# A decayed causal attention layer whose scores and weighed sums are taken as three rounded products each

## The edit

Scores and weighing become three rounded products each, except the first block of scores (128 by 128), which stays float32. ScalarE makes the high parts and VectorE the low parts: of queries and keys after they have been scaled in their PSUM bank, of the turned probabilities as they leave PSUM, and of the values when they are stored (`Oh`, `Ol` now hold them). The turning of the probabilities moves from after the key block (block 1) to its middle, after four of its eight chunks, and ScalarE copies the turned probabilities ahead of its weight rounding of block 1. The loads of `rcos` and `rsin` move to a later point, because their place in SBUF is now shared. New semaphores are declared, and the value phase waits for `v_low` where it waited for `v_kept[0]`.

```diff
@@ -173,16 +173,24 @@
             probs = sb("probs", [P, 1280], F32, one)
+            with ExitStack() as halves:
+                probs_high = sb("probs_high", [P, 1280], F32R, halves)
             probsT = sb("probsT", [P, 1280], F32, one)
-            z = [sb(f"z{e}", [P, S], F32, one) for e in range(2)]
-            gate = [sb(f"gate{e}", [P, S], F32, one) for e in range(2)]
+            z0, gate0 = sb("z0", [P, S], F32, one), sb("gate0", [P, S], F32, one)
+            with ExitStack() as halves:
+                k_low = sb("k_low", [P, S], F32R, halves)
+            z1 = sb("z1", [P, S], F32, one)
+            with ExitStack() as halves:
+                probs_low = sb("probs_low", [P, 1280], F32R, halves)
+            gate1 = sb("gate1", [P, S], F32, one)
+            rcos = sb("rcos", [P, S], F32, one)
+            rsin = sb("rsin", [P, S], F32, one)
+            z, gate = (z0, z1), (gate0, gate1)
             with ExitStack() as squared:
...
             decay = [sb(f"decay{e}", [P, S], F32, one) for e in range(2)]
-            rcos = sb("rcos", [P, S], F32, one)
-            rsin = sb("rsin", [P, S], F32, one)
             mean_r = sb("mean_r", [P, P], F32R, one)
@@ -190,6 +198,7 @@
+        q_high, k_high, q_low = r_high[0], r_high[1], r_low[1]
         qm, km = z[1][:, :], vT[:, NMEM:2 * NMEM]
@@ -439,6 +450,11 @@
             return values[:, 4 * group:4 * group + 4, j * P:(j + 1) * P]
+        def split_values(group, j):
+            at = slice(4 * group, 4 * group + 4), slice(j * P, (j + 1) * P)
+            return Oh[:, at[0], at[1]], Ol[:, at[0], at[1]]
@@ -593,6 +607,9 @@
             turns("mem0")
+            pool.wait_ge(pv_done, HEADS)
+            pool.dma_start(rcos[:], t["c_cos"]).then_inc(in_rope, 16)
+            pool.dma_start(rsin[:], t["c_sin"]).then_inc(in_rope, 16)
             turns("wo0")
@@ -753,7 +770,9 @@
                     for j in range(NT):
-                        ins = f(probsT[:, TRI[j]:TRI[j] + S - j * P], A[j][:, 0:S - j * P], ACT.Copy)
+                        ins = f(probs_high[:, TRI[j]:TRI[j] + S - j * P], A[j][:, 0:S - j * P], ACT.Copy)
+                        if j < NT - 1:
+                            ins.then_inc(p_high, 1)
                 else:
@@ -771,6 +790,17 @@
+            def high_of(i, b):
+                if i == 0:
+                    act.wait_ge(evac, PH["fox"].g(0, b) + 1)
+                    f((q_high, k_high)[b][:], (q, k)[b][:], ACT.Copy).then_inc(qk_high_made, 1)
+                    return
+                src = proj[PH["fox"].bank(b, i)]
+                act.wait_ge(qk_scaled, 2 * (i - 1) + b + 1)
+                f((q, k)[b][:, 0:P], src[:, 0:P], ACT.Copy)
+                f((q_high, k_high)[b][:], src[:], ACT.Copy).then_inc(qk_high_made, 1)
             def softmax_turn(name, i, u, before):
@@ -778,8 +808,10 @@
                     exps(u - 1, FOXW, FOXAT)
+                    high_of(i, 0)
+                    copy_probsT(u - 1, before)
                     split(name, i, 1, i)
-                    copy_probsT(u - 1, before)
+                    high_of(i, 1)
                     split(name, i, 2, i)
@@ -837,7 +869,8 @@
                         act.wait_ge(w_used, PH["val" + str(L)].n(0, 4 * group + 3) + 1)
-                    f(kept_values(group, j), v_banks[L][group][j][:].rearrange("p (h n) -> p h n", h=4), ACT.Identity,
+                    to = kept_values(group, j) if L else split_values(group, j)[0]
+                    f(to, v_banks[L][group][j][:].rearrange("p (h n) -> p h n", h=4), ACT.Identity,
                       scale=(x_roots, v_roots)[L][:, j:j + 1]).then_inc(v_kept[L], 1)
@@ -848,6 +881,9 @@
                             mem_high(c)
+                    if L == 0 and b == 2:
+                        high_of(0, 0)
+                        high_of(0, 1)
                 keep_values(L, 2)
@@ -1292,6 +1328,37 @@
+            def low_of(i, b):
+                dve.wait_ge(qk_high_made, 2 * i + b + 1)
+                src = proj[PH["fox"].bank(b, i)] if i else (q, k)[b]
+                ins = tt((q_low, k_low)[b][:], src[:], (q_high, k_high)[b][:].bitcast(F32), ALU.subtract)
+                ins.then_inc(evac if i else qk_low_made, 1)
+            def low_values(group):
+                for j in range(NT):
+                    high, low = split_values(group, j)
+                    dve.wait_ge(v_kept[0], NT * group + j + 1)
+                    stt(low, v_banks[0][group][j][:].rearrange("p (h n) -> p h n", h=4), x_roots[:, j:j + 1],
+                        high.bitcast(F32), ALU.mult, ALU.subtract).then_inc(v_low, 1)
+            def low_probs(u):
+                for j in range(NT):
+                    if j < NT - 1:
+                        dve.wait_ge(p_high, (NT - 1) * u + j + 1)
+                    else:
+                        dve.wait_ge(probs_out, u + 1)
+                    at = slice(TRI[j], TRI[j] + S - j * P)
+                    ins = tt(probs_low[:, at], A[j][:, 0:S - j * P], probs_high[:, at].bitcast(F32), ALU.subtract)
+                ins.then_inc(p_low, 1)
+            low_of(0, 0)
+            low_of(0, 1)
+            for group in range(GROUPS):
+                low_values(group)
             def softmax(u, widths, at):
@@ -1358,9 +1425,14 @@
                 if name == "fox":
-                    stt(q[:], proj[ph.bank(0, i)][:], SCALE, rms[:], ALU.mult, ALU.mult).then_inc(evac, 1)
+                    x = proj[ph.bank(0, i)][:]
+                    stt(x, x, SCALE, rms[:], ALU.mult, ALU.mult).then_inc(qk_scaled, 1)
+                    low_of(i, 0)
+                    low_probs(u - 1)
                     arrived(name, i, 1)
-                    tt(k[:], proj[ph.bank(1, i)][:], rms[:], ALU.mult).then_inc(evac, 1)
+                    x = proj[ph.bank(1, i)][:]
+                    tt(x, x, rms[:], ALU.mult).then_inc(qk_scaled, 1)
+                    low_of(i, 1)
                     head_out(u - 1, head)
@@ -1374,6 +1446,8 @@
                     head_out(u - 1, head)
+                if late:
+                    low_probs(u - 1)
                 arrived(name, i, 3)
@@ -1943,11 +2017,17 @@
-                pe.wait_ge(evac, PH["fox"].g(u, 1) + 1)
-                since(pe, probs_out, u)
-                for i in range(NT):
-                    w = P * (i + 1)
-                    mm(A[i][:, 0:w], q[:, i * P:(i + 1) * P], k[:, 0:w], start=True, stop=True).then_inc(scores, 1)
+                if u:
+                    pe.wait_ge(evac, PH["fox"].g(u, 1) + 1)
+                else:
+                    pe.wait_ge(qk_low_made, 2)
+                since(pe, p_low, u)
+                mm(A[0][:, 0:P], q[:, 0:P], k[:, 0:P], start=True, stop=True).then_inc(scores, 1)
+                for i in range(1, NT):
+                    to, at, w = A[i][:, 0:P * (i + 1)], slice(i * P, (i + 1) * P), P * (i + 1)
+                    mm(to, q_high[:, at], k_high[:, 0:w], start=True, stop=False)
+                    mm(to, q_high[:, at], k_low[:, 0:w], start=False, stop=False)
+                    mm(to, q_low[:, at], k_high[:, 0:w], start=False, stop=True).then_inc(scores, 1)
@@ -1973,15 +2053,19 @@
             def weigh_values(u, kind):
-                pe.wait_ge(probs_out, u + 1)
-                if kind == "mem":
+                if kind == "fox":
+                    pe.wait_ge(p_low, u + 1)
+                else:
+                    pe.wait_ge(probs_out, u + 1)
                     pe.wait_ge(v_out, u - HEADS + 1)
...
                     for j in range(NT):
-                        ins = mm(PV[:, j * P:S], values[:, u, j * P:(j + 1) * P], probsT[:, TRI[j]:TRI[j] + S - j * P],
-                                 start=(j == 0), stop=(j == NT - 1))
+                        to, of, at = PV[:, j * P:S], slice(j * P, (j + 1) * P), slice(TRI[j], TRI[j] + S - j * P)
+                        mm(to, Oh[:, u, of], probs_high[:, at], start=(j == 0), stop=False)
+                        mm(to, Oh[:, u, of], probs_low[:, at], start=False, stop=False)
+                        ins = mm(to, Ol[:, u, of], probs_high[:, at], start=False, stop=(j == NT - 1))
                 else:
@@ -2001,10 +2085,9 @@
                     if i == 1:
-                        pe.wait_ge(v_kept[0], HEADS)
+                        pe.wait_ge(v_low, HEADS)
                     products(name, i, 0, 0, H, par=i)
-                    products(name, i, 1, 1, H, par=i)
-                    turn_probs(u - 1, before)
+                    products(name, i, 1, 1, H, par=i, each=lambda c: turn_probs(u - 1, before) if c == 4 else None)
                     products(name, i, 2, 2, H, par=i, each=lambda c: weigh_values(u - 1, before) if c == 4 else None)
```

More of the change, by code:

```diff
@@ L300, in build @@
         turned, probs_out, pv_done, o_done = sem("turned"), sem("probs_out"), sem("pv_done"), sem("o_done")
+        qk_high_made, qk_low_made, p_high, p_low, v_low = (sem(x) for x in ("qk_high_made", "qk_low_made", "p_high", "p_low", "v_low"))
+        qk_scaled = sem("qk_scaled")
```

(6 more changed lines are left out.)

## The computation

```python
log_f = jax.nn.log_sigmoid(f_logit + b_f)
c = jnp.cumsum(log_f, axis=1).transpose(0, 2, 1)
...
def block(args):
    qi, ci, st = args                       # 128 queries of one block
    qpos = st + jnp.arange(BLOCK_Q)
    s = jnp.einsum('bhqd,bhkd->bhqk', qi, k) * scale
    s = s + ci[..., None] - c[:, :, None, :]
    s = jnp.where(key_pos[None, :] <= qpos[:, None], s, NEG)
    p = jax.nn.softmax(s, axis=-1)
    return jnp.einsum('bhqk,bhkd->bhqd', p, v)
```

## Where the time went without the edit

| what | before |
|---|---|
| time, median of 3 (lowest to highest) | 1863.04 us (1862.6 to 1863.34) |
| the profiled execution's own time | 1866.32 us |
| its span in the profile | 1864.3 us |
| granted TensorE clock, mean | 0.995 of full speed |
| busy share of TensorE's matmuls, VectorE, ScalarE, GpSimd | 98%, 45%, 39%, 42% |
| share of TensorE in the chain that ended last | 94% |
| TensorE's scores (L1950) and weighing (L1983), share of that chain | 1% and 1% |
| one VectorE operation of 128x512 out of PSUM (L1337), mean | 692 ns |

### Its profile

The page is one execution under the profiler, slowest core; times in us unless marked ns, Lnnn a source line. Parts: engine busy times, 40 slices in busy tenths (PEclk is TensorE's granted clock), DMA queues, the critical chain, the costliest instruction groups (busy, mean ns, idle before and its releaser), DMA issues.

```text
span 1864.3 us, 23620 instructions
## 1 busy us (share of the span) xinstructions
PE 1832.3 (98%) x8424; PEld 1498.0 (80%) x8424; DVE 847.5 (45%) x1494; ACT 734.5 (39%) x1159; POOL 787.5 (42%) x376
## 2 busy tenths in 40 slices
PE   8999999999999999999999999997999899999998
PEld 6877777888888777887888888886888678888887
DVE  5023334443110555543259989946333464455202
ACT  5333333333233565533343243346333364444313
POOL 4443444343444333443444444352444454444442
PEclk9999999999999999999999999998999999999999
DMA  5333333333323323333333433331233323333332
GB/s 169 111 88 91 90 80 79 97 90 90 102 90 107 97 80 91 90 91 90 102 90 101 99 95 83 82 74 51 87 100 102 91 77 92 91 101 92 112 95 97
DMA packets 294605, 174.20 MB, mean 93 GB/s; under 512 B 16400, under 2 KB 282152, under 8 KB 294528
## 3 DMA queue, kind: packets, MB, share of 16 engines
q1 hardware_dynamic: 281408, 165.10, 31.4%
q0 software_dynamic: 2448, 7.93, 1.7%
q10 hardware_dynamic: 10672, 0.14, 0.3%
HBM read 170.95 MB, written 2.20 MB: 93 GB/s over the span
## 4 chain that ended last, share of the span: by engine, by line
PE 94%; DVE 2%; ACT 2%; DMA 1%; issue 0%; POOL 0%; ACTq 0%; DVEq 0%; SPq 0%; POOLq 0%
PE proj L1858 23%; PE proj L1860 23%; PE proj L1859 22%; PE A L1950 1%; PE PV L1983 1%; PE A L2108 1%; PE A L2109 1%; PE A L2110 1%; PE A L2390 1%; PE A L2388 1%; PE A L2389 1%; PE PV L1987 1%; DMA wraw<-w_in 1%; PE A L1956 1%; PE A L1966 1%; PE A L2046 1%
## 5 line engine op out<-in xcount | busy, mean ns | idle before, releaser
L536 POOL TENSOR_TENSOR wlo<-wraw,whi 128x1024 fp32r<-128x1024 f32 (+1 forms) x305 | 724.4, 2378 | 1005.5 <-ACT whi L670 1003.4
L670 ACT ACTIVATE whi<-wraw 128x1024 fp32r<-128x1024 f32 (+1 forms) x304 | 318.5, 1048 | 777.0 <-DMA wraw<-w_in 177.6
L1858 PE MATMUL proj<-Hh,whi 128*128 128x512 f32 x1448 | 581.2, 401 | 0.5 <-DVE uv L1794 0.3
L1860 PE MATMUL proj<-Hh,wlo 128*128 128x512 f32 x1448 | 565.5, 391 | 0.0
L1859 PE MATMUL proj<-Hl,whi 128*128 128x512 f32 x1448 | 564.9, 390 | 0.0
L1858 PEld LDWEIGHTS proj<-Hh,whi 128*128 128x128 f32 x1448 | 272.6, 188 | 61.6 <-issue 4.3
L1859 PEld LDWEIGHTS proj<-Hl,whi 128*128 128x128 f32 x1448 | 272.5, 188 | 59.4 <-issue 5.0
L1860 PEld LDWEIGHTS proj<-Hh,wlo 128*128 128x128 f32 x1448 | 272.2, 188 | 57.9
L1541 DVE SCALAR_TENSOR_TENSOR A<-cin,dwT,A 128x512 f32<-128x512 f32 x232 | 175.1, 755 | 6.8
L1858 PE MATMUL proj<-Oh,whi 128*128 128x512 f32 x256 | 101.1, 395 | 0.7 <-DVE Ol L1341 0.7
L1860 PE MATMUL proj<-Oh,wlo 128*128 128x512 f32 x256 | 99.7, 389 | 0.0
(11 more groups left out here) (436 smaller groups left out, 2799.1 us busy)
## 6 DMA issues: line engine op xcount, KB each, us to landing
wraw<-w_in SPq DMA_DIRECT2D x68, 512.0 KB, 3.8
wraw<-fox_w_in SPq DMA_DIRECT2D x57, 512.0 KB, 3.8
wraw<-ret_w_in SPq DMA_DIRECT2D x44, 512.0 KB, 3.8
wraw<-w_up SPq DMA_DIRECT2D x44, 512.0 KB, 3.9
wraw<-w_out SPq DMA_DIRECT2D x40, 512.0 KB, 4.0
wraw<-w_down SPq DMA_DIRECT2D x22, 512.0 KB, 3.6
wraw<-w_mem_kv SPq DMA_DIRECT2D x16, 512.0 KB, 4.0
wraw<-conv_pw_w SPq DMA_DIRECT2D x8, 512.0 KB, 3.9
```

What stands on the lines that cost most here:

```text
L536: pool.tensor_tensor(wlo[s][:, 0:r, :], wraw[s][:, 0:r, :], whi[s][:, 0:r, :].bitcast(F32), ALU.subtract).then_inc(w_lo, 1)
L670: f(whi[s][:, 0:r, :], wraw[s][:, 0:r, :], ACT.Copy).then_inc(w_hi, 1)
L1858: mm(dst, whi[s][:, c, :], xh, start=(first and c == 0), stop=False)
L1860: ins = mm(dst, wlo[s][:, c, :], xh, start=False, stop=(last and c == chunks - 1))
```

## Expected

TensorE was taken to bound the attention turns: 3.5 to 8.9 us saved over twelve heads, less 1 to 2 us for first-turn residues and 0.5 to 1 us for late turns, net -1 to -7 us; forecast 1859.2 us, range 1855.5 to 1863.5 us.

## Measured

About level: a run takes 0.42% less time than it did.

| what | before | after |
|---|---|---|
| time, median of 6 each | 1863.12 us | 1854.99 us (1853.61 to 1857.1) |
| ratio, 95% interval | | 0.9958 [0.9948, 0.9968], 6 to 10 us less |
| the profiled execution's own time | 1866.32 us | 1857.1 us |
| its span | 1864.3 us | 1855.1 us |
| granted TensorE clock, mean | 0.995 | 0.995 |

The time fell by 8.1 us, which lies outside the predicted range of 1855.5 to 1863.5 us by half a microsecond. The profiled executions of both kernels are above their medians, by 3.2 us before and 2.1 us after, so their spans (9.2 us apart) overstate the difference a little.

A forecast was written before the change was run, and what follows sets the result against it.

The forecast's parts named there:

- TensorE bounds the turns, and its own savings count in full: Twelve attention turns: TensorE's instructions stand back to back, so its saved time counts fully if other engines' new steps hide.
- the price of the wide products: Scores and weighing: rounded products cost 0.23 us for 512 columns, 0.12 us for 256; scores fall from 2.16 to 1.80 us.
- the 128-column block of the weighing: Narrow block of each head's weighing: three rounded products take 0.19 to 0.64 us, making the weighing 1.78 to 2.23 us.
- the dear side: Weighing's 128-column block: each rounded product as long as the float32 block, 0.21 us, so 0.64 us for three.
- what it gave back: Attention turns: losses against the saving, 1 to 2 us once in the first turn and 0.5 to 1 us on late turns.
- late turning: Attention turns: turning the probabilities 12 products, 2.7 us, earlier costs 0.5 to 1 us on late turns.
- The way to the other side: Turning mid key block: TensorE waits 0.7 us in eleven turns; with dear 128-column product, 1868 us; slower given 0.11.
- the wait for the last value residues: First turn's projection: waits for VectorE's residues of the last value group, 1 to 2 us once.
- the later code: Code after the attention phase: the prediction gave no term or size for any change there.

## Review

### Why the prediction was wrong

**The main cause of the measured outcome.** Scores and weighing in float32 cost TensorE 2.16 us each per head; as three rounded products they cost 1.79 and 1.91 us. A turn became 0.65 us shorter (21.84 to 21.19 us), and twelve heads make 7.8 us. The first turn gave back 1.3 us (22.47 us long, with a wait of 1.0 us for the last residues of the values), in a second trace 1.5 us. The attention phase shows 6.6 us less in one pair of traces and 6.3 us in a second. With the scores alone put back to float32 a turn took 21.58 us, with the weighing alone put back 21.45 us, so the two parts account for the whole difference of a turn. The median fell by 8.1 us; the remaining 1.5 to 1.8 us have no cause shown.

**Right: TensorE bounds the turns, and its own savings count in full.** VectorE's and ScalarE's extra work of 46 and 17 us over the phase stayed hidden; no matmul after the first turn waits.

**Right: the price of the wide products.** The prediction took 0.23 us for 512 columns and 0.12 us for 256 and put the scores at 1.80 us; they took 1.79 us. In float32 the 1,280 columns went at 1.69 ns a column, rounded ones at about 0.45 ns. The Trainium skill, page "FP8 and Floating Point Precision", section "TensorE Precision Notes", states that true FP32 takes four passes through the array. By that rule, with a rounded product as one pass, the ratio would be 4; the measured 1.69 / 0.45 = 3.8 comes near it.

**The failed step: the 128-column block of the weighing.** The prediction bounded its three rounded products between 0.19 us and 0.64 us, the latter if each were as slow as a float32 block, and said that it leaned to the dear side. They took 0.29 us, near the cheap one. With the first block of scores rounded as well, three more such products took 0.29 us again. The forecast of 1859.2 us is 3.9 us under the kernel before; with the middle of what it gave back, some 2.2 us, it rests on about 0.5 us saved a head. That is the middle of its own 0.29 to 0.74 us, so the lean is in the words and not in the number. The turns show 0.65 us, 1.8 us more over twelve heads. (The bounds as stated add up to a net of 0.5 to 7.4 us, not 1 to 7; this changes little.)

**A second term that was not there: late turning.** The prediction charged 0.5 to 1 us, with no row for the size, because the probabilities are turned 2.7 us earlier. In the first trace TensorE waited for none: in the tightest turn the normalisation on VectorE ended at 245.15 us and the turning began at 245.88 us, 0.7 us later. In the first turn of a second trace the normalisation ended only 0.06 us ahead, and the weight load of the turning waited for it:

```profile
118.14 1.07 PEld L2046 LDWEIGHTS A<-ident,probs 128*128 128x128 f32 x10 [0.27 <-DVE probs L1389]
```

The turning's first product still began 0.23 us after the product ahead of it, the usual step, and lost less than 0.1 us by it. The way to the other side that the prediction named, 0.7 us of waiting in each of eleven turns, did not happen. The move brought nothing either: with the turning put back between the blocks the kernel took 1855.43 us, a ratio to before of 0.9957 against 0.9958. It only widened the slack between the last residue and the weighing from 0.24 to 2.96 us.

**Right: the wait for the last value residues,** forecast at 1 to 2 us, was 1.01 us in the profile (1.15 us in a second trace), and it is gone where the weighing is float32.

**A third term, put at nothing without a reason: the later code.** The median fell by 8.1 us and the attention phase by 6.3 to 6.6 us. With the narrow block and what was given back sized as measured the forecast would have been 1863.1 - 7.8 + 1.3 = 1856.6 us, inside the range; the measured 1854.99 us is lower still. So the two mis-sized terms explain 2.6 us of the miss of 4.2 us, and not that the time fell below the low end of 1855.5 us. What carried it there stays open.

After the attention TensorE has the same instructions in all kernels, and two executions of the same changed kernel differ by 1.9 us there. In three of the eight traces, of both kernels, one stretched VectorE residue adds about 1 us to that code. The stage of the dilated attention is less easily put down to chance: it took 65.1 and 63.9 us in two traces of the kernel before and 61.1 to 62.9 us in six traces with all or part of the change. Against that, both traces of the kernel before are of executions some 3 us above its median, and with scores or weighing alone put back the median rose over the changed kernel's by 6.0 and 3.4 us, where the attention phase rose by 4.2 and 2.4 us and the later code was as short as in the changed kernel, 1492.2 and 1492.3 us. The change also moved the loads of `rcos` and `rsin` and shifted tiles in SBUF; no run put these back. The interval of the ratio, 6 to 10 us, holds the attention's share alone.

### What to carry to other kernels

Where TensorE has no waits, price a change of number format product by product, from start to start, and at every width that occurs. For a width that no row shows, look for another instruction of that width. Here the kernel before had ten transposes of 128 columns in every turn, each with its own weight load:

```profile
229.74 1.25 PE L1966 MATMUL A<-ident,probs 128*128 128x128 f32 x10
```

The last one's record is 0.27 us long, so the nine steps ahead of it took 0.11 us each. Three products at that pace are 0.33 us, an estimate that would have closed the range far below 0.64 us.

Three rounded products instead of one float32 product save TensorE about a fifth of the time at 512 columns and a seventh at 256 (0.37 against 0.43 us), and lose at 128 columns (0.29 us, and a turn 0.11 us longer than with the float32 block), so the narrow block of the scores is rightly kept in float32. Moving a step earlier on the engine that bounds bought slack here, and no time; first check whether anything waited there.

### What the runs showed of the hardware that was not expected

A rounded product of 128 columns does not go by its columns alone: the first of three began 0.06 us ahead of the next, as the columns would have it, but the others 0.11 to 0.12 us, as much as a product of 256 columns takes (0.12 us). The weight loads of that stretch fit this: they start at 254.02, 254.12 and 254.24 us, 0.11 us apart, and each product starts 0.05 to 0.06 us after its load, at 254.07, 254.18 and 254.30 us. The third of these is already the wide product behind the block. The ten transposes of a turn, also 128 columns with a load each, keep the same 0.11 us. So by the trace the loads set the pace of the narrow products; no run varied them.

One VectorE residue of 128x512 took 2.77 us instead of 0.69 us, and TensorE then waited 0.60 us for it ahead of the output projection. Changed kernel, GpSimd and VectorE:

```profile
445.19 2.40 POOL L552 TENSOR_TENSOR wlo<-wraw,whi 128x1024 fp32r<-128x1024 f32 x1 [2.85 <-ACT whi L687]
445.38 2.77 DVE L1408 TENSOR_TENSOR Ol<-ob,Oh 128x512 fp32r<-128x512 f32 x1
...
448.20 0.50 PE L1932 MATMUL proj<-Oh,whi 128*128 128x512 f32 x1 [0.60 <-DVE Ol L1408]
```

The same pair in the kernel before, where VectorE began first:

```profile
451.87 0.69 DVE L1341 TENSOR_TENSOR Ol<-ob,Oh 128x512 fp32r<-128x512 f32 x1
452.00 2.81 POOL L536 TENSOR_TENSOR wlo<-wraw,whi 128x1024 fp32r<-128x1024 f32 x1 [2.98 <-ACT whi L670]
```

Whichever began first ran at its usual length and the other one was stretched: with GpSimd 0.19 us ahead VectorE lost 2.1 us, with VectorE 0.13 us ahead GpSimd lost 0.4 us. The Trainium skill, page "SBUF — State Buffer", section "Who interferes with whom", has this rule: a VectorE instruction with two SBUF inputs contends with a GpSimd instruction that reads SBUF for a shared pair of ports, the lock on it is exclusive, and the order of issue decides who blocks. The traces agree: the one behind lost nearly the time that the first one still had to run (2.21 and 0.56 us). In the second trace of the changed kernel GpSimd was 0.02 us ahead and the residue took 2.92 us. In the second trace of the kernel before GpSimd was 0.07 us ahead, the residue took 2.87 us and TensorE waited 0.70 us, so it is not the change's own.
